# Rows of the running sums spread over all partitions by a rounded product over 48 rows that hold two parts

**Trace summary.** How to read it: one execution, slowest core, us unless ns; L and a number is a source line. 1 busy time by engine, 2 the same in 40 slices (tenths; PEclk the granted TensorE clock), 3 DMA queues, 4 the chain that set the end, 5 groups by cost and what they waited for, 6 DMA issues and landing times. The chain is left out here.

```text
span 1153.8 us, 20884 instructions
## 1 busy us (share of the span) xinstructions
PE 1070.4 (93%) x8366; PEld 937.2 (81%) x8366; DVE 669.7 (58%) x1421; ACT 530.3 (46%) x1171; POOL 504.5 (44%) x417
## 2 busy tenths in 40 slices
PE   5989979999999998997989999999899988999996
PEld 2787778888878787886878889899788978788875
DVE  5889862874745566665655535634545354454464
ACT  3533444304323222324576855746734544565543
POOL 0541342100434444653584563555442436455431
PEclk9999989999999999999999999999989999899999
DMA  9534324948498999632122322232311232333311
GB/s 366 222 119 170 110 73 157 397 163 329 185 378 329 401 398 385 237 145 79 74 110 75 111 74 75 74 111 74 111 38 38 74 112 110 110 110 116 140 37 37
DMA packets 25872, 186.27 MB, mean 161 GB/s; under 512 B 4144, under 2 KB 4912, under 8 KB 5680
## 3 DMA queue, kind: packets, MB, share of 16 engines
q1 hardware_dynamic: 24192, 184.77, 41.8%
q10 hardware_dynamic: 432, 0.18, 0.1%
q0 software_dynamic: 1152, 0.00, 0.1%
HBM read 196.46 MB, written 1.05 MB: 171 GB/s over the span
## 5 line engine op out<-in xcount | busy, mean ns | idle before, releaser
L3109 POOL TENSOR_TENSOR wL<-ring,wH 128x512 fp32r<-128x512 f32 x210 | 277.3, 1334 | 289.8 <-ACT wH L1588 289.4
L706 PE MATMUL bank<-xH,wH 128*128 128x256 f32 x832 | 258.6, 311 | 15.9 <-DVE xL L2230 7.1
L706 PE MATMUL bank<-xH,wL 128*128 128x256 f32 x832 | 239.1, 287 | 0.0
L706 PE MATMUL bank<-xL,wH 128*128 128x256 f32 x832 | 238.7, 287 | 0.0
L706 PEld LDWEIGHTS bank<-xH,wH 128*128 128x128 f32 x832 | 162.8, 196 | 33.0 <-issue 14.0
L3109 POOL TENSOR_TENSOR wL<-ring,wL 128x512 fp32r<-128x512 f32 x80 | 109.4, 1387 | 173.0 <-ACT wL L1588 173.0
L706 PEld LDWEIGHTS bank<-xH,wL 128*128 128x128 f32 x832 | 163.2, 196 | 4.7 <-issue 4.3
L706 PEld LDWEIGHTS bank<-xL,wH 128*128 128x128 f32 x832 | 162.9, 196 | 0.0
L1588 ACT ACTIVATE wH<-ring 128x512 fp32r<-128x512 f32 x264 | 154.4, 619 | 8.4 <-PE bank L706 5.3
L706 PE MATMUL bank<-ring,xg 128*128 128x256 f32 x640 | 146.0, 381 | 7.7 <-DMA ring<-in_exw 7.7
L2230 DVE SCALAR_TENSOR_TENSOR sz<-ring,cact,sz 128x512 f32<-128x512 f32 x154 | 141.3, 917 | 4.3
(11 more groups left out here) (219 smaller groups left out, 1934.7 us busy)
## 6 DMA issues: line engine op xcount, KB each, us to landing
ring<-in_wts SPq DMA_DIRECT2D x123, 1024.0 KB, 5.0
ring<-in_exw SPq DMA_DIRECT2D x32, 1536.0 KB, 10.3
ring<-in_wts SPq DMA_DIRECT2D x1, 1152.0 KB, 5.1
xT<-in_xT SPq DMA_DIRECT2D x1, 1024.0 KB, 13.4
out<-hT SPq DMA_DIRECT2D x4, 256.0 KB, 2.5
cst<-in_cst SPq DMA_DIRECT2D x1, 800.0 KB, 6.4
ring<-in_wts SPq DMA_DIRECT2D x1, 640.0 KB, 4.5
vec<-in_vec SPq DMA_DIRECT2D x1, 217.0 KB, 5.5
```

Source lines behind the costliest of these rows:

```text
L706: return pe.matmul(o, l, r, start=start, stop=stop, skip_group_check=True)
L3109: return pool.tensor_tensor(o, x, h.bitcast(F32), ALU.subtract)
```

**Timings so far.**

| what | value |
|---|---|
| time, median of 3 runs | 1161.23 us |
| the profiled execution's own time | 1156.01 us |
| its span | 1153.8 us |
| TensorE busy (matmul / weight load) | 1070.4 us (93%) / 937.2 us (81%) |
| VectorE, ScalarE, GpSimd busy | 669.7, 530.3, 504.5 us |
| matmul records of the spreading products, 16 rows x 256 | 64 records, two for each of 32 products, mean 420 ns |
| VectorE scalar_tensor_tensor, 128x256, PSUM operand | mean 478 ns |
| TensorE's granted clock, 985 to 990, 990 to 995, 995 to 1000 us | 1.00, 0.63, 0.68 of full |

**Computes.**

```python
g = jnp.cumsum(g, axis=-1)                      # delta rule, in each chunk of 64
decay = jnp.exp(jnp.where(lower, g[..., :, None] - g[..., None, :], -jnp.inf))
...
log_f = jax.nn.log_sigmoid(f.astype(jnp.float32) + f_bias.astype(jnp.float32))
cum = jnp.cumsum(log_f, axis=1)                 # forgetting attention
...
logits = logits + (c_b[..., :, None] - cum_k[..., None, :])
p = jax.nn.softmax(jnp.where(mask, logits, -jnp.inf), axis=-1)
```

**Modification.** The 16 rows are kept as a tile `cumR` of 48 rows of type fp32r: rows 0 to 15 hold the rounded sums, rows 32 to 47 what the rounding left, the rest is zero. `pickR` holds the identity twice at the same rows, so that one fp32r product adds both parts. VectorE fills the tiles in `decays`; in `forgets` it gets one subtraction, behind ScalarE's copy, on which the first attention head then waits.

```diff
+        pickR = sb("pickR", [48, 16], F32R)
+        cumR = sb("cumR", [48, T], F32R)
...
+            def spread(p, x):
+
+                return mm(p, pickR[:, x:x + 1].broadcast_to([48, 128]), cumR[:, :])
...
-                        m = mm(p[:, 256 * i:256 * i + 256], C("ident", 16, 128)[:, x:x + 1].broadcast_to([16, 128]), gcT)
+                        m = spread(p[:, 256 * i:256 * i + 256], x)
...
-                until(5, (dec_a, 9))
+                until(5, (dec_d, "fl"))
...
-                e.wait_ge(dec_a, 9)
-                mm(p[:, 0:256], C("ident", 16, 128)[:, h:h + 1].broadcast_to([16, 128]), ncT).then_inc(fh_p[0].up(h))
+                e.wait_ge(dec_d, "fl")
+                spread(p[:, 0:256], h).then_inc(fh_p[0].up(h))
...
-                fn(ncT, banks[5][0:16, 0:256], ACT.Copy, -1.0).then_inc(dec_a.up(9))
+                fn(cumR[0:16, :], banks[5][0:16, 0:256], ACT.Copy, -1.0).then_inc(dec_a.up(9))
...
+                ts(cumR[:, :], cst[0:48, 0:256], 0.0, ALU.mult).then_inc(dec_d.up("z"))
+                cp(pickR[:, :], C("ident", 48, 16)).then_inc(dec_d.up("k"))
+                e.wait_ge(dec_d, "k")
+                cp(pickR[32:48, :], cst[32:48, CIDX["ident"] + 32:CIDX["ident"] + 48]).then_inc(dec_d.up("kl"))
                 yield
                 e.wait_ge(dec_p, 2)
-                cp(gcT, banks[5][0:16, 0:256]).then_inc(dec_d.up(9))
+                e.wait_ge(dec_d, "z")
+                cp(cumR[0:16, :], banks[5][0:16, 0:256]).then_inc(dec_d.up("h"))
+                e.wait_ge(dec_d, "h")
+                minus(cumR[32:48, :], banks[5][0:16, 0:256], cumR[0:16, :]).then_inc(dec_d.up(9))
...
+                yield
+                e.wait_ge(dec_a, 9)
+                stt(cumR[32:48, :], banks[5][0:16, 0:256], -1.0, cumR[0:16, :].bitcast(F32), ALU.mult, ALU.subtract).then_inc(dec_d.up("fl"))
```

More of the change, by code:

```diff
@@ L454, in build_program @@
         glx = small[:, 256:320]
-        gcT = small[0:16, 320:576]
         eA = small[:, 576:592]
         fx, fm, cum = s3(0), s3(1), s3(2)
-        ncT = small[0:16, 320:576]
         fs = small[:, 576:640]
@@ L550, in build_program @@
         dec_p = sig("dec_p", range(6))
-        dec_d, dec_a = sig("dec_d", range(14)), sig("dec_a", range(10))
+        dec_d, dec_a = sig("dec_d", [*range(9), "z", "k", "kl", "h", *range(9, 14), "fl"]), sig("dec_a", range(10))
         pj_p = sig("pj_p", TILES)
```

**Forecast.** TensorE was taken to set the pace. Savings of 7.2 us (attention) and 6.0 us (delta rule), 13.2 us at most, less 0.8 us for the first head and 4 us of waits, net about 8 us: 1153 us, range 1147 to 1159.

**Outcome.** Faster: a run takes 0.73% less time than it did.

The changed kernel takes 1151.83 us, the median of seven runs (1148.45 to 1155.28), beside 1159.19 us for the kernel before in seven runs. The ratio is 0.9927, with a 95% interval of 0.9904 to 0.9949. A ratio is estimated from all runs and is not the quotient of the two medians, which is 0.9937. The profiled execution took 1151.83 us, with a span of 1149.6 us where the kernel before had 1153.8.

A forecast was written before the change was run, and what follows sets the result against it.

The forecast's parts named there:

- TensorE is the limit of the attention: Forgetting-attention stretch: TensorE is busy 29.97 of 30 us, so work leaving its queue should come off nearly one for one.
- 48 rows cost the same as 16: Each rounded spread: only the 256 streaming columns set the time, so 48 rows of weights take 0.17 us per spread.
- the delta rule's pairs save 6.0 us: Delta-rule part: eight pairs of spreads each go from 1.05 to 0.30 us, saving 0.75 us each, 6.0 us.
- a third of the sum, 4 us, turns into waits: Both parts: some gain, 4 us, is lost to waits for splits of weights and each head's softmax chain.
- the later first head costs 0.8 us: Ahead of the first attention head: the added VectorE subtraction, about 0.5 us plus a handover, costs 0.8 us.
- the strongest way to the other side: Later first head lengthens TensorE's pause and low-clock stretch, VectorE delays copies, slots become waits: about 1164 us; slower, chance 0.05.

**Why the direction and the size were forecast, and which steps failed.**

**The outcome and its main cause.** The change takes the kernel from 1159.19 to 1151.83 us, ratio 0.9927. The whole gain comes from the 16 attention heads: with the new product there alone the kernel took 1151.51 us (ratio 0.9930), and with it in the delta rule alone 1161.44 us (1.0014, no gain). In the attention TensorE's queue sets the pace, and each spread held it for 0.62 us. Now it holds it for 0.22 us in even heads and 0.00 us in most odd heads, because one rounded pass replaces two and because 48 rows, unlike 16, can run beside the product behind. From head 2 to head 15 the same stretch shrinks from 116.39 to 110.46 us.

**That TensorE is the limit of the attention: held for the most part.** The forecast argued from TensorE's 29.97 busy us of 30. The slots of heads 2 to 15 gave about 6.6 us (seven even heads at 0.40, five odd at 0.62, two odd at 0.36), and the product behind each even spread another 0.10 us, 7.3 us together. Of that 5.9 us arrived at the end of the stretch. The trace shows 0.7 us of the rest as longer waits: one for GpSimd's part of a weight split, 1.00 us where it was 0.50 us, and two new ones, 0.3 us in all, of the transposes of the probabilities for VectorE's softmax.

**That 48 rows cost the same as 16, since only the columns count: failed.** The forecast put every head at 0.17 us and gave the whole effect to the rounding. Two runs separate the causes. With 48 rows in fp32, unrounded and with two passes, the kernel was still faster at 0.9941. With the rounded product on 16 rows alone, every slot was 0.31 us and the ratio only 0.9965. The taller product gains in two ways. In odd heads, whose next product lies in rows 64 to 127, it runs beside that product and costs nothing. In even heads it saves the difference from 0.31 to 0.22 us, and 0.10 us more in the product behind. With the tile moved to rows 64 to 111 the even heads got 0.00 us and the odd ones 0.22 us, so the half of the rows where the product lies decides it. Ahead of products on 128 rows, in the delta rule, the step held: a rounded pair took 0.43 us on 16 rows and on 48. The forecast for heads 2 to 15, 14 times 0.45 or 6.3 us, came near the 7.3 us by luck: the slots of even and odd heads average 0.15 us, beside the 0.17 us that it assumed for all.

The Trainium skill, page "TensorEngine Tiling (Array Packing)", section "Key Properties", says that changing the tiling mode drains TensorE and that different tiles can work in parallel; its section "Available Configurations" lists modes of 64 and of 32 rows. If 16 rows run in a 32-row mode ahead of products of the 64-row mode, and 48 rows in a 64-row mode like them, both effects follow from that. The traces agree with it: 0.09 us less in even heads, a full overlap in odd ones. No record here names the mode itself, so this reading is argued and not shown.

**That the delta rule's pairs save 6.0 us: failed.** This was the wrong term of the sum. A pair's slot did fall from 1.05 to 0.43 us (0.30 us was assumed), and the eight pairs gave 5.0 us. Then TensorE waited for VectorE by as much, 1.2 us longer in each of the four groups: in the first group 1.64 us instead of 0.43, so that the product behind the wait started at 593.85 us instead of 593.89. VectorE works its queue in order, and the differences that read the spreads stand behind the convolution and the scaling of the last projection tiles; they began at 587.51 us instead of 587.54. With three convolution steps of that queue cut to half their columns, three of the four waits fell, by 0.4 to 0.8 us, and the fourth rose by 0.2 us, as two scalings in the same queue took 1.92 us instead of 0.87 us. The longer waits were not free either: behind one of them, 1.33 us long, the granted clock fell to 0.66 of full from 740 to 745 us, and with the delta rule alone changed the mean clock of twelve runs was 0.973 beside 0.976. The forecast read "TensorE is the limit" from the attention and carried it over to a stage where it has another limit.

**That a third of the sum, 4 us, turns into waits: too low, and wrong in place.** It was spread over both parts. In fact all of the delta rule's 5.0 us went, and in the attention 1.4 us of 7.3.

**That the later first head costs 0.8 us: too high for the wait, and open for the clock.** TensorE's wait there rose from 0.48 to 0.92 us, by 0.44 us. Around that pause the granted clock falls to its lower level, 1.2 GHz, before and after the change alike. In the four steps of 5 us from 985 us it was 1.00, 0.63, 0.68 and 1.00 of full before and 0.97, 0.50, 0.51 and 1.00 after. By these means the low stretch grew from about 7 to about 10 us, part of what the forecast named as the strongest way to the other side. No run ties that to the later head: with the delta rule alone changed, and the first head as before, the last three of these steps were at 0.79, 0.50 and 0.50, and with 48 rows in fp32, where the head is late as well, at 0.83, 0.50 and 0.99.

**The total.** The forecast, 1153 us, meant 8 us off, and 7.4 us came. It landed in part by luck, because two errors largely cancelled: 6.0 us too much from the delta rule, and a general discount of 4 us of which the attention needed 1.4 us.

**What stays open.** The attention stretch shows 5.9 us, the medians 7.4 us (interval 5.9 to 11 us by the ratio). Heads 0 and 1, ahead of that stretch, gave 1.4 us by their slots, less 0.44 us for the longer wait, which makes about 6.9 us. The rest is inside the scatter: single runs of one kernel differ by 7 to 9 us and go with the granted clock (24 runs of the kernel before: about 8 us for each 0.01 of mean clock). The two profiled executions themselves differ by only 4.2 us, since the changed one reached head 2 1.35 us later (1007.30 against 1005.95), with its stretches at the lower clock in other places. What sets those places, no run settles. The kernel with the tile on rows 64 to 111 kept nearly the whole stretch (110.70 us) and yet took 1155.70 us, at a mean clock of 0.973; that too stays open.

**What to carry to other kernels.**

An engine that is full in one stage says nothing of the next: read each stage's own waits, and for a shortened product ask whether the engine that reads it would have been there earlier. On TensorE, look at which rows a small product uses beside the product behind it: ahead of a product on 64 rows, a rounded one on 48 rows in the half that the neighbour leaves free cost nothing, where 16 rows cost 0.31 us. Test the parts of a change one by one, since here the part that gave the change its name was not the only cause.

**What was not expected of the hardware.**

More rows made a product cheaper. Ahead of products on 64 rows, a rounded product of 256 columns held the queue for 0.31 us on 16 rows, 0.22 us on 48 rows in the same half, and 0.00 us on 48 rows in the other half. Two passes in fp32 on 48 rows also cost nothing in the other half (both started within 0.02 us of the neighbour's passes), while on 16 rows they cost 0.62 us in either case. Ahead of products on 128 rows, in the delta rule, the number of rows made no difference: a pair held the queue for 0.43 us rounded on 16 or on 48 rows, and for 1.05 and 1.06 us in fp32.
